# A two-layer hybrid decoder trunk: the substitution's preparation in two steps, and weight pieces prepared ahead of the dilated softmax

## The diff under test

`dn_G` is cut in two. Its transposition stays in `dn_G` and stands behind unit 24 instead of 25; the rest (the transposition of a factor, a product, two copies) becomes `dn_H`, at the end of unit 25's steps, behind the softmax. The substitution's eight portions move one unit on, from units 26 to 33 to units 27 to 34, each at the end of its unit's steps instead of the beginning, and `dn_T` moves from 34 to 35. In the six units that hold a dilated softmax (25, 26, 31, 32, 37, 38) `ahead` stands between the scores and the softmax, so the second weight piece is rounded and split there.

```diff
-SOLVE_FIRST, SOLVE_UNITS = 26, 8
+SOLVE_FIRST, SOLVE_UNITS = 27, 8
...
-    put(24, ("ahead",), ("dn_kkE",), ("dn_Uc",), ("dn_qkE",))
-    put(25, ("dn_G",))
-    for n, pairs in enumerate(solve_parts()):
-        put(SOLVE_FIRST + n, ("dn_S", n))
-    put(SOLVE_FIRST + SOLVE_UNITS, ("dn_T",), ("dn_wide",))
+    put(24, ("ahead",), ("dn_kkE",), ("dn_Uc",), ("dn_qkE",), ("dn_G",))
...
+    put(25, ("dn_H",))
+    for n in range(SOLVE_UNITS):
+        put(SOLVE_FIRST + n, ("dn_S", n))
+    put(SOLVE_FIRST + SOLVE_UNITS, ("dn_T",), ("dn_wide",))
...
-    return [("sc", a, t, j) for j in range(last_part(a, t) + 1)] + [("soft", a, t)]
+    return [("sc", a, t, j) for j in range(last_part(a, t) + 1)] + [("ahead",)] * (a != "m") + [("soft", a, t)]
...
             def dn_G(step, layer):
                 dve.wait_ge(*after("scalar", ("dn_Uc",), layer))
+                blocks_of = d_Uc.rearrange("p n i -> p i n").unsqueeze(2).broadcast_to([P, SUB, GROUPS_OF, NT * H])
+                nc.vector.transpose(g_L.rearrange("p m i -> p i m"), blocks_of).then_inc(part("vector", step), 1)
+
+            def dn_H(step, layer):
+                dve.wait_ge(*after("vector", ("dn_G",), layer))
                 if layer == 0:
                     dve.wait_ge(start["tab_loaded"], 16)
-                blocks_of = d_Uc.rearrange("p n i -> p i n").unsqueeze(2).broadcast_to([P, SUB, GROUPS_OF, NT * H])
-                nc.vector.transpose(g_L.rearrange("p m i -> p i m"), blocks_of)
                 own_next(nc.vector.transpose(g_b, brk...), layer)
                 stt(g_L, g_L, -1.0, g_b.unsqueeze(1).broadcast_to([P, SUB, SUB]), ALU.mult, ALU.mult)
                 for v in g_T:
                     last = nc.vector.tensor_copy(v, const("first")...)
                 own_next(last, layer)
```

More of the change, by code:

```diff
@@ L1871, in _ @@
                      "dn_g1": dn_g1, "dn_gc": dn_gc, "dn_row": dn_row, "dn_cv": dn_cv, "dn_silu": dn_silu,
-                     "dn_bT": dn_bT, "dn_bE": dn_bE, "dn_decay": dn_decay, "dn_kkE": dn_kk, "dn_qkE": dn_qk, "dn_G": dn_G, "dn_S": dn_S, "dn_T": dn_T, "dn_X": dn_X, "dn_TX": dn_TX, "dn_wide": dn_wide, "dn_ws": dn_ws, "dn_ds": dn_ds, "dn_oc": dn_oc, "dn_o": dn_o, "dn_oss": dn_oss,
+                     "dn_bT": dn_bT, "dn_bE": dn_bE, "dn_decay": dn_decay, "dn_kkE": dn_kk, "dn_qkE": dn_qk, "dn_G": dn_G, "dn_H": dn_H, "dn_S": dn_S, "dn_T": dn_T, "dn_X": dn_X, "dn_TX": dn_TX, "dn_wide": dn_wide, "dn_ws": dn_ws, "dn_ds": dn_ds, "dn_oc": dn_oc, "dn_o": dn_o, "dn_oss": dn_oss,
                      "b_out": b_out, "k_norm": k_norm, "sc": sc, "soft": soft,
```

## What the kernel has to compute

```python
def hybrid_layer(x, ...):
    proj = einsum('bsd,de->bse', rms_norm(x, norm_g), w_in)
    y_a = mla_branch(...)               # latent attention
    y_b = gated_deltanet_branch(...)    # holds chunk_gated_delta_rule
    y_c = dilated_branch(...)           # holds dilated_window_attention
    branch_out = einsum('bsnc,ncd->bsnd', stack([y_a*silu(z_a), y_b*silu(z_b), y_c*silu(z_c)]), w_branch)
    return x + einsum('bsd,de->bse', sum(sigmoid(gates) * branch_out), w_out)

def chunk_gated_delta_rule(q, k, v, g, beta):
    lower = where(strict, einsum('bhncd,bhnmd->bhncm', k*beta, k) * decay, 0)
    sol = triangular_solve(lower + eye(64), rhs, lower=True)
    ...
def dilated_window_attention(q, k, v, window, dilation):
    s = where(valid, q @ k.T * hd**-0.5, -inf)
    m = max(s); e = exp(s - m); den = sum(e); o = e @ v / den; lse = m + log(den)
```

## Where the time went without the edit

| | before |
|---|---|
| time, median of 2 runs | 786.8 us (786.32 to 787.28) |
| the profiled execution's own time | 787.95 us |
| its span | 786.2 us |
| TensorE busy | 766.7 us, 98% |
| VectorE busy | 586.6 us, 75% |
| ScalarE busy | 477.9 us, 61% |
| GpSimd busy | 183.6 us, 23% |
| chain that ended last | PE 89%, ACT 5%, DVE 3%, issue 2%, DMA 1% |
| splitting a piece (L1464) | 240 times, 1261 ns on average |
| rounding a piece (L1130) | 239 times, 1017 ns on average |

### Profiler output for the unedited kernel

One profiled execution on the slowest core, in us unless ns is written; L12 is line 12 of the kernel. 1 busy time (PEld: TensorE's weight loads), 2 busy tenths in 40 slices (PEclk: granted clock), 3 DMA queues, 4 the chain that ended last, 5 costly groups with the idle time before them and its releaser, 6 DMA issues.

```text
span 786.2 us, 12173 instructions
## 1 busy us (share of the span) xinstructions
PE 766.7 (98%) x4506; PEld 660.4 (84%) x4506; DVE 586.6 (75%) x846; ACT 477.9 (61%) x1073; POOL 183.6 (23%) x187
## 2 busy tenths in 40 slices
PE   7999999979999999999999999999799999999998
PEld 6999888858888888888899998888588888888886
DVE  6687878969887487776656886887897954958763
ACT  6869475658496654354457777765576956543451
POOL 1255105203232002421023521231050500116100
PEclk9999999998999999999999999999899999999999
DMA  7656554434555246465575563555246453554551
GB/s 240 212 184 204 159 145 132 155 118 150 162 160 186 90 145 191 122 200 169 158 195 179 159 192 105 181 158 163 81 140 192 130 161 107 185 187 149 178 182 54
DMA packets 73041, 124.97 MB, mean 159 GB/s; under 512 B 9757, under 2 KB 17047, under 8 KB 72983
## 3 DMA queue, kind: packets, MB, share of 16 engines
q1 hardware_dynamic: 72560, 124.13, 51.4%
q10 hardware_dynamic: 423, 0.06, 0.0%
HBM read 122.06 MB, written 1.05 MB: 157 GB/s over the span
## 4 chain that ended last, share of the span: by engine, by line
PE 89%; ACT 5%; DVE 3%; issue 2%; DMA 1%; SPq 0%; ACTq 0%
PE bank L787 22%; PE bank L789 22%; PE bank L788 22%; PE bank L769 3%; PE bank L771 3%; PE bank L770 3%; ACT w_hi L1130 2%; PE bank L874 2%; PE bank L817 1%; PE bank L927 1%; ACT at L1399 1%; DVE w_lo L1464 1%; PE bank L888 1%; ACT at L1196 1%; PE bank L922 1%
## 5 line engine op out<-in xcount | busy, mean ns | idle before, releaser
L1464 DVE TENSOR_TENSOR w_lo<-raw,w_hi 128x1024 fp32r<-128x1024 f32 (+4 forms) x240 | 295.2, 1261 | 94.1 <-ACT w_hi L1130 91.8
L787 PE MATMUL bank<-w_hi,hT 128*128 128x512 f32 (+2 forms) x704 | 280.1, 398 | 9.9 <-ACT at L1199 8.0
L1130 ACT ACTIVATE w_hi<-raw 128x1024 fp32r<-128x1024 f32 (+4 forms) x239 | 234.7, 1017 | 84.5 <-PE bank L789 73.2
L789 PE MATMUL bank<-w_hi,hT 128*128 128x512 f32 (+2 forms) x704 | 272.6, 387 | 0.0
L788 PE MATMUL bank<-w_lo,hT 128*128 128x512 f32 (+2 forms) x704 | 272.6, 387 | 0.0
L787 PEld LDWEIGHTS bank<-w_hi,hT 128*128 128x128 f32 x704 | 134.0, 190 | 37.6 <-ACT at L1199 9.0
L789 PEld LDWEIGHTS bank<-w_hi,hT 128*128 128x128 f32 x704 | 133.9, 190 | 26.2
L788 PEld LDWEIGHTS bank<-w_lo,hT 128*128 128x128 f32 x704 | 134.2, 191 | 23.3
L1933 POOL TENSOR_TENSOR sm<-sm,tab 128x8 f32<-128x8 f32 (+3 forms) x46 | 59.6, 1297 | 225.6 <-ACT dn L1344 78.7
L1399 ACT ACTIVATE at<-at,sm 128x128 f32<-128x128 f32 (+1 forms) x64 | 29.6, 463 | 50.4 <-DVE sm L1781 26.4
L769 PE MATMUL bank<-hT,w_hi 128*128 128x256 f32 x192 | 54.9, 286 | 0.0
(11 more groups left out here) (228 smaller groups left out, 977.1 us busy)
## 6 DMA issues: line engine op xcount, KB each, us to landing
raw<-in_w_in SPq DMA_DIRECT2D x168, 512.0 KB, 4.2
raw<-in_w_branch SPq DMA_DIRECT2D x24, 512.0 KB, 4.4
raw<-in_w_out SPq DMA_DIRECT2D x16, 512.0 KB, 4.3
raw<-in_w_in SPq DMA_DIRECT2D x8, 384.0 KB, 5.4
raw<-in_w_in SPq DMA_DIRECT2D x8, 320.0 KB, 4.7
raw<-in_mla_w_kv_b SPq DMA_DIRECT2D x8, 256.0 KB, 2.9
raw<-in_mla_w_q_b SPq DMA_DIRECT2D x4, 384.0 KB, 3.4
xs<-in_x SPq DMA_DIRECT2D x2, 512.0 KB, 5.3
```

The costliest lines, as they stand in the source:

```text
L787: mm(o, src[0][:, a, tok], hi[:, k, :], start=starts and p == k == 0, stop=False)
L789: last = mm(o, src[1][:, a, tok], hi[:, k, :], start=False, stop=ends(u, p) and k == k1 - k0 - 1)
L1130: av(view(w_hi, q % SPLIT, k1 - k0, n), view(raw, q % RAW, k1 - k0, n), ACT.Copy).then_inc(hi_done, 1)
L1464: tt(view(w_lo, q % SPLIT, k1 - k0, n), view(raw, q % RAW, k1 - k0, n), view(w_hi, q % SPLIT, k1 - k0, n).bitcast(F32), ALU.subtract).then ...
```

## Forecast, written ahead of the run

TensorE, busy 98% of the span, was the bound, so only its holes and slow stretches could be won. Net 3.7 + 3.0 - 1.5 - 0.1 = 5.1 us a layer, twice 10.2, so 776.6 us, between 769 and 785.

## Measured

New time over old: 1.008, so slower.

The changed kernel takes 793.3 us (median of 9 runs, 792.16 to 794.34) against 786.75 us before (median of 8), a ratio of 1.008 with a 95% interval of 1.0069 to 1.0091: slower, where faster was forecast.

The account below looks back on a forecast made before the run.

Parts of the forecast that it names:

- The hole ahead of unit 27: TensorE's 3.34 us wait for ScalarE's eviction, in each layer: the eviction was to come 3.7 us earlier.
- the clock stays up there: Behind unit 27's late start, TensorE's clock was to stay off its lower level, winning another 3 us a layer.
- The 1.0 us for one rounding less ahead of the eviction: Before unit 27: eviction another 1.0 us earlier, beyond exponentials 2.7 us earlier, as one rounding no longer stands behind them.
- waits for an eviction, a rounding and a split, so its transposes may hold TensorE some 1.5 us: Second softmax, each layer: delayed by these three steps, its transposes might hold TensorE, a loss of 1.5 us.
- VectorE, nearly full: Stage behind, each layer: with only a 2.67 us wait to use up, VectorE loses 0.1 us of the lead.
- The way to the other side: Next ten units: later substitution and earlier splits make TensorE wait for weights, clock falls anyway; 789 us, no own chance.

## Review

### Why the prediction was wrong, and where it was right

The main cause of the slowdown: in the units that hold the second half of a dilated group, the second weight piece now stands between the scores and the softmax, and there it comes behind an eviction. ScalarE evicts first, then rounds the piece; VectorE splits it; only then come the maximum and the second half's exponentials, and behind these, in ScalarE's order, the copy of the first half's transposes, for which TensorE stands 2.86 us in the first group and 1.54 us in the second. With the pieces put back behind the softmax in these second halves alone the kernel took 783.96 instead of 793.3 us. With the weight pieces moved and nothing else changed, it took 793.21 us against 786.67. In what follows, lag is how much later than in the kernel before the same TensorE instruction starts.

- **The hole ahead of unit 27 gets shorter and the clock stays up there: right.** Before, TensorE stood 3.34 us there for an eviction, and ran at the lower clock behind it. The forecast was 3.7 us won by an earlier start and 3 us by the clock, in each layer. In layer one the start of unit 27 came 3.89 us earlier, and the clock, at 1.00 instead of 0.50 (2.4 instead of 1.2 GHz), brought 2.76 us; layer two had 3.90 and 2.25 us. But these belong to the preparation in two steps: with that alone, the kernel took 777.81 us, and with the weight pieces moved alone unit 27 did not start earlier. The 1.0 us for one rounding less ahead of the eviction came (0.9 us), but it was no gain of the moved piece, whose split ahead of the maximum made the exponentials as much later: with all weight pieces behind the softmax the start of unit 27 gained 3.91 us, with them ahead of it 3.89.
- **The second softmax "waits for an eviction, a rounding and a split, so its transposes may hold TensorE some 1.5 us": the step that failed.** The chain was named but not added up, and its end was not seen: it is not the second softmax's transposes that hold TensorE but those of the first half's softmax, finished at 171.45, whose copy on ScalarE stands behind the second exponentials and began at 180.64. The wait behind unit 27 is 2.86 us and costs 3.13 us of lag in layer one. In layer two TensorE's clock fell to 0.50 behind it, and the step is 4.72 us. And the same order stands in the second group, which the forecast left out: there the wait is 1.54 us and the step 1.78 us. So 4.9 and 6.5 us a layer stand where 1.5 were set. Added up from the rows of the changed kernel: the eviction takes 4.3 us and ends at 174.7, the rounding takes 1.1, the split 1.1, the maximum and its negation 1.5, the exponentials 2.4 and the copy 0.6, so TensorE goes on at 181.3, where unit 27 had ended at 178.4. With the pieces behind the softmax, the second exponentials began at 174.00, where the eviction ended, and neither wait was left.
- **VectorE, nearly full, "lets some of the lead be lost, which I set at 0.1 us": failed as well.** From unit 30 on 0.50, 1.11 and 0.93 us a layer went to two weight pieces and an eviction, and 0.24 us and more later: some 2.8 us. The cause that was named, VectorE nearly full, is not it: with the weight pieces behind the softmax and the substitution's portions moved to the beginning of their units' steps, the waits for weight pieces vanished and the kernel took 778.03 us instead of 783.35. It is the place of the portions. At the end of the steps they run late, right ahead of a split that TensorE waits for, and there three more of the eight run beside GpSimd, with a product of 1.06 to 1.15 us that took 0.19 to 0.28 us at the beginning of the steps. How much each of the two costs was not tried.
- **The way to the other side, TensorE waiting for weights until the lead is eaten (789 us): half right.** The waits for weights came, but the portions at the beginning took them away and the kernel with the weight pieces ahead of the softmax still took 789.77 us. The larger part is the wait for the softmax.

In the Trainium skill, "PSUM — Partial Sum Buffer", section "Engine vs sequencer instructions", the queues of ScalarE and VectorE are said to be strictly first in, first out. The trace agrees: with the first half's transposes finished at 171.45, ScalarE sat idle 2.62 us for the second exponentials, and only behind them, at 180.64, made the copy.

The steps of the lag, summed for layer one (start of unit 27, clock, wait behind it, unit 30, second group, unit 36, unit 37, later): -3.89 - 2.76 + 3.13 + 0.50 + 1.78 + 1.11 + 0.93 + 0.24 = +1.04 us; for layer two +3.31 us, together the 4.3 us by which the spans differ.

### What to carry to other kernels

When a step is moved ahead of another in a fixed order, follow it on every engine that has a part in it: a weight piece is a rounding on one engine and a split on the next, and what already stands ahead of it in the first engine's order (here an eviction of 4.3 us) comes to stand ahead of all that the second does. Judge such a move in every unit that it touches, not in the one that has the hole; here it was worth nothing in the first halves and cost 9.3 us in the second. Look, too, at what already stands behind the step that is held up: here a copy that had been ready for 9.2 us. Moving that copy ahead of the second softmax was not tried. And work that has slack, like the substitution's portions, did better here at the beginning of a unit's steps than at their end, right ahead of a split that is waited for: 5.3 us, a part of which may be GpSimd's work beside the late portions.

### What the runs showed of the hardware

The same hole does not always bring the clock down: in the changed kernel, behind the wait of 2.86 us for the copied transposes, TensorE's granted clock stayed at 1.00 in layer one (180 to 186 us) and fell to 0.50 in layer two, and after it the lag was 1.6 us larger there (4.72 - 3.13). What decides between them was not tried. With the portions moved to the beginning of their units' steps, and the weight pieces still ahead of the softmax, it was the other way: 0.50 at 182 to 184 us in layer one, and 1.00 at 570 to 572 us in layer two.

A small product on VectorE took almost four times as long while GpSimd worked. The first portion's product in the changed kernel, with GpSimd's row beside it:

```profile
183.43 1.04 POOL L2098 TENSOR_TENSOR gate<-gate,sm 128x512 f32<-128x512 f32 x1
...
183.58 1.02 DVE L1664 TENSOR_TENSOR dn<-dn 128x60 f32<-128x60 f32 x1
```

and in the kernel before, with GpSimd idle:

```profile
175.96 0.27 DVE L1660 TENSOR_TENSOR dn<-dn 128x60 f32<-128x60 f32 x1
```

In the Trainium skill, "GPSIMD Engine Reference", section "8. Key points", GpSimd shares its interfaces to SBUF with VectorE, and contends with VectorE's instructions that have two inputs there. The trace agrees, with 1.02 against 0.27 us for the same product, and the next product, of 128x56, took 0.26 us once GpSimd had stopped; no run here separates the interface from other causes.
